# Second layer's query weights requested one gather earlier, and their spare products dealt in four pieces

## The chip, the cores and the metric

One core of one Trainium2 chip runs the kernel. The metric is the device time of one execution in microseconds (us), given as the median of several runs. Engines are named as the profile names them: PE (TensorE), DVE (VectorE), ACT (ScalarE), POOL (GpSimd) and SP (SyncE).

## The reference

Two transformer layers run over 256 context tokens and 256 latent tokens of width 1024, all in float32. Each layer has a token mixer (latent attention in the first, grouped-query attention with normalised queries and keys in the second) and then a channel mixer that fetches, for each token and each of 8 heads, the 16 best of 16,384 experts. Context tokens leave after the first layer; the result is the RMS-normalised latent stream. Cut to what the change touches:

```python
def gqa_project(h, w_qkv, q_norm, k_norm):
    q, k, v = jnp.split(h @ w_qkv, [1024, 1280], axis=-1)
    q = rmsnorm(q.reshape(b, n, 2, 4, 128), q_norm)
    k = rmsnorm(k.reshape(b, n, 2, 128), k_norm)
    ...
def peer_ffn(h, w_query, sub_k1, sub_k2, u_tab, v_tab):
    ...
        a = gelu(einsum('td,thkd->thk', tc, u_tab[ec]))
        return einsum('thk,thkd->td', gc * a, v_tab[ec])
```

## The kernel before, in words

The 512 tokens are four chunks of 128: 0 and 1 are context, 2 and 3 latent. The expert layer is a stream of 768 steps, 16 for each of 48 units (a unit is one head of one chunk); steps 0 to 511 belong to the first layer (`FIRST` is 32 units), 512 to 767 to the second. In a step POOL issues one gather (L667): 128 rows of 8 KB, one expert's u and v for each token, 1 MB into one of some 15 slots of the tile `arena`. DVE multiplies the u part with the token and sums (`dots`, L2140), ACT makes the gelu (L1528) and a scaled diagonal for each step (L1535), and PE adds the diagonal times the v part into four banks (L1282 in `combine`; the last two steps of a chunk in `last_products`, L1255). `slots_free` counts pairs of steps whose v part PE has read; a slot is used again when its count is reached. A table, `place`, gives each step its slot: steps 500 and 501 lie in slots 10 and 11, step 509 in 7, 510 in 8 and 511 in 9.

All other work is dealt into this stream by hand. Each engine runs one list of instructions in program order and waits on semaphores that others raise. Chunks 0 to 2 have their second-layer keys and values made early, in the stream. What is left between step 511 and step 512 is the function `second_layer` of each engine: chunk 3's last output is added, normalised (`z_rows`, L1711, on ACT), transposed on PE (`mix_transposes`, L688), scaled into the tile `hT` in eight copies, four on ACT (L1717) and four on DVE (L2195), and multiplied with the key and value weights (`last_rows`, L1100). The queries of chunk 2, whose `hT` is ready long before, are made in two products of eight steps each (`query_rows`, L1108): number 3 with half 0 of the query weights, number 5 with half 1. A step is one product of a 128x128 and a 128x512 piece; the profile shows it as two rows. The queries and the keys are then squared and normalised (`raw_squares`, L1727, ACT), turned (DVE, L2211 to L2228) and transposed (`turned_transposes`, L1116); the attention (L1129 and after) needs the transposed keys, and ACT's exponentials come behind its squares of number 5.

Number 5 serves as filling: its steps are put on PE where PE would wait for another engine. In the kernel before there are three pieces, of two, two and four steps.

SP issues the weight loads. Both halves of the query weights go into freed slots, half 0 (2 MB) into 10 and 11, half 1 into 7 and 8. SP waits for the landing of the last gather of the first layer, then for the half's slots (L569), and issues the half (L570):

```python
                final = FIRST * TOPK - 1
                sp.wait_ge(gathered[self.place[final]], 16 * self.turn[final])
                for i in range(2):
                    sp.wait_ge(slots_free, self.last_holder(((10, 11), (7, 8))[i]) // 2 + 1)
                    sp.dma_start(self.w_q_half[i], d["w_qkv"][:, i]).then_inc(w_q_loaded[i], 16)
```

The third part of the same matrix, the key and value weights, is loaded in the same way and size much earlier, at L556.

Of the kernel before, what the change touches and what calls it, by code (L numbers as in the profile page):

```python
# [14 lines left out]
KD = D // P  # L15
# [12 lines left out]
TOPK = 16  # L28
# [14 lines left out]
FIRST = H * NC  # L43
# [36 lines left out]
class Kernel:  # L80
# [4 lines left out]
    def sem(self, name):  # L85

        self.names += 1
        handle = self.nc.alloc_semaphore(name=f"{name}_{self.names}")
        self.phase_sems.append(handle)
        return handle  # L90
# [30 lines left out]
    def hT_at(self, k, at, width):  # L121

        part = at // CTX
        return self.hT[part][:, k, at - part * CTX:at - part * CTX + width]
# [138 lines left out]
    def trunk(self):  # L263
# [81 lines left out]
        gathered = [sem(f"gathered{i}") for i in range(16)]  # L345
# [91 lines left out]
        def raw_of(i):  # L437

            what = RAW[i]
            keys = not isinstance(what, str)  # L440
            chunk = what if keys else 2 if what[0] == "q" else 3
            return keys, chunk, GKV if keys else 4
# [7 lines left out]
        with nc.Block() as block:  # L450
            @block.sync
            def _(sp):
# [108 lines left out]
                for j in range(8, 2 * H):  # L561
                    job(j)
                    if j == 12:
                        sp.wait_ge(evac_done, 2)
                        sp.dma_start(self.gate_f, self.mod_row(0, LAT, G_F)).then_inc(gate_lat_loaded, 16)
                final = FIRST * TOPK - 1
                sp.wait_ge(gathered[self.place[final]], 16 * self.turn[final])
                for i in range(2):
                    sp.wait_ge(slots_free, self.last_holder(((10, 11), (7, 8))[i]) // 2 + 1)  # L569
                    sp.dma_start(self.w_q_half[i], d["w_qkv"][:, i]).then_inc(w_q_loaded[i], 16)  # L570
# [101 lines left out]
            def _(pe):  # L672
# [11 lines left out]
                def transposes(c, src, banks, done):  # L684
                    for q in range(2):
                        for k in range(4):
                            kk = 4 * q + k
                            last = nc.tensor.transpose(banks[q][:, k * P:(k + 1) * P], src[:, c * D + kk * P:c * D + (kk + 1) * P], ident[:])  # L688
                        last.then_inc(done, 1)
# [394 lines left out]
                def mix_transposes(c):  # L1084

                    pe.wait_ge(z_ready, c + 1)
                    transposes(c, h, (bank[6], bank[7]), zt_done)
# [9 lines left out]
                def last_rows(cols, b):  # L1097

                    for k in range(KD):
                        last = nc.tensor.matmul(b[:, cols], hT_at(k, MIX_TO[3], P), self.w_kv[:, k, cols], start=(k == 0), stop=(k == KD - 1))  # L1100
                    last.then_inc(raw_done, 1)

                def query_rows(i, half, ks=range(KD)):

                    c = raw_of(i)[1]
                    pe.wait_ge(w_q_loaded[half], 16)
                    for k in ks:
                        last = nc.tensor.matmul(bank[RAW_BANK[i]][:], hT_at(k, MIX_TO[c], P), self.w_q_half[half][:, k, :], start=(k == 0), stop=(k == KD - 1))  # L1108
                    if ks[-1] == KD - 1:
                        last.then_inc(raw_done, 1)  # L1110

                def turned_transposes(i):

                    pe.wait_ge(turned, i + 1)
                    for j in range(raw_of(i)[2]):
                        last = nc.tensor.transpose(bank[TURN_BANK[i]][:, j * P:(j + 1) * P], raw_temps(i)[2][:, j, :], ident[:])  # L1116
                    last.then_inc(ptr_done, 1)
# [45 lines left out]
                def g_attention(first, between):  # L1163

                    for u in range(H + 3):
                        if u < H:
                            g_scores(first + u)
                        if u in between:
                            between[u]()
                        if 1 <= u <= H:  # L1170
                            g_transposes(first + u - 1)
                        if 2 <= u < H + 2:
                            g_values(first + u - 2)
                        if u >= 3 and first == 0:
                            g_out(u - 3)
# [11 lines left out]
                def second_layer():  # L1187

                    query_rows(3, 0)
                    pe.wait_ge(ptr_copied, 3)  # L1190
                    mix_transposes(3)
                    query_rows(5, 1, range(0, 2))
                    pe.wait_ge(zt_copied, 8 * NC)
                    last_rows(slice(0, GKV * P), bank[RAW_BANK[4]])
                    pe.wait_ge(acc_copied, 4 * NC)
                    pe.wait_ge(acc_free, NC)
                    last_rows(slice(GKV * P, 2 * GKV * P), bank[1])
                    turned_transposes(3)
                    query_rows(5, 1, range(2, 4))
                    turned_transposes(4)  # L1200
                    query_rows(5, 1, range(4, KD))
                    pe.wait_ge(ptr_copied, 5)
                    pe.wait_ge(gv_copied, NC)
                    g_attention(0, {3: lambda: turned_transposes(5)})
                    query_rows(6, 0)
                    pe.wait_ge(hf_ready, NC + 1)
                    transposes(2, h, (bank[2], bank[3]), ft_done)
                    pe.wait_ge(ft_copied, 10)
                    first_query(0, 0, 1)
                    pe.wait_ge(keys_loaded, 256)  # L1210
                    pe.wait_ge(q_copied, 19)
                    score(0, self.keys).then_inc(sc_done, 1)
                    turned_transposes(6)
                    query_rows(7, 1)
                    first_query(1, 0, 1)
                    pe.wait_ge(q_copied, 20)
                    pe.wait_ge(tops_done, 17)
                    pe.wait_ge(ptr_copied, 7)

                    def next_score():  # L1220
                        score(1, keys_next).then_inc(sc_done, 1)

                    def tops_taken():
                        pe.wait_ge(tops_done, 18)

                    def first_group():
                        pe.wait_ge(o_copied, 3 * H + 2)
                        combine(FIRST, 0)

                    def second_group():  # L1230
                        late_out(0, 0, 3)
                        combine(FIRST, 1)

                    g_attention(H, {0: next_score, 2: lambda: turned_transposes(7), 4: first_group, 5: tops_taken, 7: second_group})
                    late_out(0, 3, 5)
                    combine(FIRST, 2)
                    late_out(0, 5, H)
                    late_out(1)
                    combine(FIRST, 3)
                    pe.wait_ge(hf_ready, NC + 2)  # L1240
                    transposes(3, h, (bank[6], bank[7]), ft_done)
                    pe.wait_ge(ft_copied, 12)
                    third_job()
# [1315 lines left out]
```

## Time and profile before

| | us |
|---|---|
| median of three runs | 2374.59 (2373.09 to 2376.26) |
| the profiled execution's own time | 2372.36 |
| its span | 2370.6 |
| PE busy | 1636.6 (69%) |
| DVE busy | 1553.1 (66%) |
| ACT busy | 850.6 (36%) |
| POOL busy | 929.8 (39%) |
| DMA moved | 928.41 MB, mean 392 GB/s |

The span runs from the first to the last recorded instruction; the run's time has 1.76 us around it. Busy shares are means over a span of several hundred stages, so they do not say what bounds any one of them. The change lies between the layers, at 1575 to 1612 us, and is read from the chain of waits and the order of time there.

### The profile page before, as it was taken

The page shows a single profiled execution, that of the slowest core. Times are in us where ns is not written, and L with a number is a line of the kernel's source. Part 1 is how long each engine was busy: PE and PEld are TensorE (multiplying, and loading weights), DVE is VectorE, ACT ScalarE, POOL GpSimd, SP SyncE. Part 2 cuts the span into 40 slices and gives each one's busy share as a digit, 9 for nine tenths or more (in the row PEclk, how much of TensorE's full clock was granted, in tenths as well). Part 3 has the DMA queues.
Part 4 walks back from the last instruction along what each step waited for, and adds up shares of the span by engine and source line. Part 5 has one row for each costly group of instructions (what it writes and reads, how often), then busy time and mean ns, then how long its engine had stood idle before and what let it go on. Part 6 is the DMA issues. An engine that isn't in the chain of part 4 may idle for free.

```text
span 2370.6 us, 27264 instructions
## 1 busy us (share of the span) xinstructions
PE 1636.6 (69%) x9141; PEld 716.2 (30%) x9141; DVE 1553.1 (66%) x3642; ACT 850.6 (36%) x2538; POOL 929.8 (39%) x832
## 2 busy tenths in 40 slices
PE   7997887767776666768655555679787755545654
PEld 3654543323333223323111111125453311111111
DVE  1226667887766667777777666554868877766554
ACT  2223444345443333443423433233423332332322
POOL 1112343544343444544444444410343544444441
PEclk8999998988888788988777877689998987777677
DMA  9997999999999999999999999982699999999996
GB/s 400 381 360 289 356 389 419 420 421 418 421 421 419 418 418 420 419 420 420 419 420 409 421 421 421 420 337 82 259 385 418 420 421 421 421 421 421 422 421 254
DMA packets 140156, 928.41 MB, mean 392 GB/s; under 512 B 17120, under 2 KB 23040, under 8 KB 33264
## 3 DMA queue, kind: packets, MB, share of 16 engines
q0 software_dynamic: 112816, 807.16, 82.6%
q1 hardware_dynamic: 27056, 119.50, 12.6%
q8 instruction: 72, 1.18, 0.2%
q14 instruction: 68, 0.56, 0.1%
q10 hardware_dynamic: 144, 0.01, 0.0%
HBM read 925.46 MB, written 1.15 MB: 391 GB/s over the span
## 4 chain that ended last, share of the span: by engine, by line
DMA 46%; PE 26%; DVE 15%; issue 5%; ACT 4%; POOL 3%; SPq 0%; POOLq 0%; DVEq 0%; ACTq 0%
DMA arena<-in_uv,small 44%; PE bank L1282 11%; DVE arena L2140 7%; PE bank L728 3%; POOL arena L667 3%; PE bank L693 2%; ACT aux L1535 2%; PE bank L150 1%; PE bank L1108 1%; PE bank L714 1%; PE bank L875 1%; DMA arena<-in_ada 1%; DVE aux L2062 1%; PE bank L705 1%; PE bank L1159 1%
## 5 line engine op out<-in xcount | busy, mean ns | idle before, releaser
L1282 PE MATMUL bank<-arena,aux 64*64 64x512 f32 x6016 | 962.5, 789 | 648.3 <-ACT aux L1535 609.5
L667 POOL DMA_INDIRECT arena<-in_uv,small x764 | 893.9, 1170 | 1240.3 <-PE bank L1282 896.6
L2140 DVE CUSTOM_DVE_ANT_0 arena<-arena,h 128x1024 f32<-128x1024 f32 x764 | 920.6, 1224 | 498.4 <-DMA arena<-in_uv,small 467.3
L1282 PEld LDWEIGHTS bank<-arena,aux 64*64 64x64 f32 x6016 | 273.6, 176 | 1284.6 <-ACT aux L1535 728.6
L1528 ACT ACTIVATE small<-small 128x4 f32<-128x4 f32 (+2 forms) x198 | 40.5, 205 | 1167.3 <-DVE small L2140 1167.3
L1519 ACT ACTIVATE aux<-small 128x64 f32<-128x64 f32 x768 | 204.4, 336 | 11.3 <-issue 2.6
L1535 ACT ACTIVATE aux<-aux,small 128x64 f32<-128x64 f32 x768 | 204.9, 336 | 6.8 <-ACT small L1528 0.5
L728 PE MATMUL bank<-hT,aux 128*128 128x256 f32 (+1 forms) x752 | 163.7, 374 | 5.0 <-DMA aux<-in_w_query 2.6
L728 PEld LDWEIGHTS bank<-hT,aux 128*128 128x128 f32 x752 | 134.1, 197 | 48.5 <-issue 27.7
L1491 ACT ACT_TABLE_LOAD x67 | 86.0, 1283 | 1.2
L2140 DVE DVE_READ_ACCUMULATOR2_ANT small<- 128x1 f32 x768 | 63.0, 82 | 0.0
L145 POOL DMA_DIRECT2D mod_rows<-aux x24 | 12.4, 522 | 125.0 <-DVE aux L1927 78.0
L1508 ACT ACT_TABLE_LOAD x47 | 60.3, 1283 | 0.8
L150 PE MATMUL bank<-arena,aux 128*32 128x512 f32 x288 | 39.3, 659 | 15.6 <-DMA arena<-in_ada 9.3
L693 PE MATMUL bank<-arena,hT 128*128 128x384 f32 x128 | 45.9, 519 | 3.5 <-ACT hT L1388 3.0
L2060 DVE MAX8 aux<-bank 128x8 f32<-128x128 f32 x84 | 25.0, 297 | 30.9 <-PE bank L736 17.6
L714 PE MATMUL bank<-arena 128*128 128x256 f32 x192 | 44.8, 383 | 0.0
L714 PEld LDWEIGHTS bank<-arena 128*128 128x128 f32 x192 | 35.8, 190 | 11.0 <-issue 3.7
L2004 DVE TENSOR_TENSOR aux<-bank,aux 128x256 f32<-128x256 f32 x16 | 6.8, 425 | 48.2 <-ACT aux L1412 39.9
L2089 DVE TENSOR_TENSOR aux<-small 128x512 f32<-128x512 uint32 x46 | 31.7, 690 | 2.9
L693 PEld LDWEIGHTS bank<-arena,hT 128*128 128x128 f32 x128 | 25.9, 205 | 23.5 <-ACT hT L1388 4.1
L2091 DVE TENSOR_TENSOR aux<-aux,small 128x512 f32<-128x512 f32 x46 | 31.8, 692 | 1.6
(262 smaller groups left out, 1555.2 us busy)
## 6 DMA issues: line engine op xcount, KB each, us to landing
arena<-in_ada SPq DMA_DIRECT2D x36, 1024.0 KB, 10.3
aux<-in_w_query SPq DMA_DIRECT2D x43, 512.0 KB, 7.9
arena<-in_uv,small POOLq DMA_INDIRECT x764
arena<-in_w_head SPq DMA_DIRECT2D x16, 512.0 KB, 10.0
hT<-in_ada SPq DMA_DIRECT2D x7, 1024.0 KB, 8.7
arena<-in_w_qkv SPq DMA_DIRECT2D x3, 2048.0 KB, 8.3
h<-in_ada SPq DMA_DIRECT2D x5, 1024.0 KB, 12.9
arena<-in_w_o SPq DMA_DIRECT2D x4, 1024.0 KB, 9.8
```

The lines of the kernel that those rows point to most:

```text
L150: last = self.nc.tensor.matmul(bank[s * Q:(s + 1) * Q, :], cs[:, k, :], weights[:, 2 * s:2 * s + 2, :], start=(k == 0), stop=(k == KD - 1))
L667: nc.gpsimd.indirect_dma_start(out=slot_at(pos), out_offset=None, in_=d["uv"][unit // FIRST], in_offset=bass.IndirectOffsetOnAxis(ap=self. ...
L693: last = nc.tensor.matmul(b[:, 0:HALF], hT_at(k, c * P, P), self.w_in[half][:, k, :], start=(k == 0), stop=(k == KD - 1))
L714: last = nc.tensor.matmul(b[:, half * 256:half * 256 + 256], wq_head[:, k, half * P:half * P + P], cT[:, k, at:at + 256], start=(k == 0), ...
L728: last = nc.tensor.matmul(Q_BANK[:, side * 256 + at:side * 256 + at + width], weights[:, k, :], hT_at(k, lo, width), start=(k == 0), stop= ...
L1282: last = nc.tensor.matmul(bank[2 * r + m][out:out + 64, :], self.dg[rr, (s + o) % 8, :], slot_at(at)[rr, cols], start=first, stop=False)
L1491: nc.scalar.activation(self.warm, self.iota[:, 0:1], ACT.Gelu).then_inc(warmed, 1)
L1508: nc.scalar.activation(self.gate[:, m % 4, :], self.top, ACT.Exp, bias=self.nb, accum_out=self.es).then_inc(gate_done, 1)
L1519: last = nc.scalar.mul(self.gid[:, k, :], self.ident2, self.gate[:, m % 4, g * GRP + k:g * GRP + k + 1])
L1528: nc.scalar.activation(self.w[:, n % 2, ks], self.a[:, n % 2, ks], ACT.Gelu).then_inc(gelu_done, 1)
L1535: nc.scalar.mul(self.dg[:, s % 8, :], self.gid[:, k % GRP, :], self.w[:, n % 2, k:k + 1]).then_inc(diag_ready, 1)
L2140: last = nc.vector.tensor_tensor_reduce(out=slot_at(at)[:, 0:D], in0=slot_at(at)[:, 0:D], in1=h[:, c * D:(c + 1) * D], scale=1.0, scalar=0 ...
```

## The change

SP waits for gather 510 in place of gather 511 before it issues half 0. The wait of half 1 on slot 8 (step 510) stays as it is. On PE, number 5's filling becomes four pieces of two steps: a piece stands ahead of the transposes of chunk 3, which was behind them, and the pieces behind it each stand one place earlier.

```diff
-                final = FIRST * TOPK - 1
-                sp.wait_ge(gathered[self.place[final]], 16 * self.turn[final])
+                late = FIRST * TOPK - 2
+                sp.wait_ge(gathered[self.place[late]], 16 * self.turn[late])
                 for i in range(2):
                     sp.wait_ge(slots_free, self.last_holder(((10, 11), (7, 8))[i]) // 2 + 1)
                     sp.dma_start(self.w_q_half[i], d["w_qkv"][:, i]).then_inc(w_q_loaded[i], 16)
...
                     query_rows(3, 0)
+                    query_rows(5, 1, range(0, 2))
                     pe.wait_ge(ptr_copied, 3)
                     mix_transposes(3)
-                    query_rows(5, 1, range(0, 2))
+                    query_rows(5, 1, range(2, 4))
                     pe.wait_ge(zt_copied, 8 * NC)
                     last_rows(slice(0, GKV * P), bank[RAW_BANK[4]])
                     pe.wait_ge(acc_copied, 4 * NC)
                     pe.wait_ge(acc_free, NC)
                     last_rows(slice(GKV * P, 2 * GKV * P), bank[1])
                     turned_transposes(3)
-                    query_rows(5, 1, range(2, 4))
+                    query_rows(5, 1, range(4, 6))
                     turned_transposes(4)
-                    query_rows(5, 1, range(4, KD))
+                    query_rows(5, 1, range(6, KD))
```

PE from the first query product to the key rows, before; `w_q_loaded0` and `w_q_loaded1` are the landings of the two halves, `z_ready` is the normalised output (a matmul row here is one step):

```order
L1108 MATMUL bank<-arena,hT 128x512 [waits w_q_loaded0_134]
L1108 MATMUL bank<-arena,hT 128x512 x7
L688 MATMUL bank<-ident,h 128x128 [waits z_ready_143,ptr_copied_153]
L688 MATMUL bank<-ident,h 128x128 x7
L1108 MATMUL bank<-arena,hT 128x512 [waits w_q_loaded1_135]
L1108 MATMUL bank<-arena,hT 128x512
L1100 MATMUL bank<-arena,hT 128x256 [waits zt_copied_145]
```

The same place on PE in the changed kernel:

```order
L1108 MATMUL bank<-arena,hT 128x512 [waits w_q_loaded0_134]
L1108 MATMUL bank<-arena,hT 128x512 x7
L1108 MATMUL bank<-arena,hT 128x512 [waits w_q_loaded1_135]
L1108 MATMUL bank<-arena,hT 128x512
L688 MATMUL bank<-ident,h 128x128 [waits z_ready_143,ptr_copied_153]
L688 MATMUL bank<-ident,h 128x128 x7
L1108 MATMUL bank<-arena,hT 128x512 [waits w_q_loaded1_135]
L1108 MATMUL bank<-arena,hT 128x512
L1100 MATMUL bank<-arena,hT 128x256 [waits zt_copied_145]
```

Two steps and a wait for half 1 stand ahead of the transposes now, and two steps still stand behind them. Next, PE from the turned query transposes to the first score, before:

```order
L1116 MATMUL bank<-ident,aux 128x128 x3
L1108 MATMUL bank<-arena,hT 128x512 [waits w_q_loaded1_135]
L1108 MATMUL bank<-arena,hT 128x512
L1116 MATMUL bank<-ident,h 128x128 [waits turned_151]
L1116 MATMUL bank<-ident,h 128x128
L1108 MATMUL bank<-arena,hT 128x512 [waits w_q_loaded1_135]
L1108 MATMUL bank<-arena,hT 128x512 x3
L1129 MATMUL bank<-arena 128x512 [waits gv_copied_154,ptr_copied_153]
```

And in the changed kernel:

```order
L1116 MATMUL bank<-ident,aux 128x128 x3
L1108 MATMUL bank<-arena,hT 128x512 [waits w_q_loaded1_135]
L1108 MATMUL bank<-arena,hT 128x512
L1116 MATMUL bank<-ident,h 128x128 [waits turned_151]
L1116 MATMUL bank<-ident,h 128x128
L1108 MATMUL bank<-arena,hT 128x512 [waits w_q_loaded1_135]
L1108 MATMUL bank<-arena,hT 128x512
L1129 MATMUL bank<-arena 128x512 [waits gv_copied_154,ptr_copied_153]
```

Two steps have gone from the place between the turned key transposes and the first score.

## Rows read from the trace of the kernel before

**Rows 1.** The page: shares of the chain of waits by engine, whole span.
```profile
DMA 46%; PE 26%; DVE 15%; issue 5%; ACT 4%; POOL 3%; SPq 0%; POOLq 0%; DVEq 0%; ACTq 0%
```

**Rows 2.** Busy time by window, second layer: PE, PEld, DVE, ACT, POOL, clock, DMA share, GB/s.
```profile
1756.00:1900.00 144.00, 105.07 (x673) 57.95 (x668) 117.09 (x330) 45.59 (x143) 70.45 (x57) 0.92 1.02 419
```

**Rows 3.** The chain of waits between the layers, pieces: start us, us, what.
```profile
1578.12 7.34 DMA arena<-in_w_qkv
1585.50 7.15 PE bank L1108 x16
...
1594.01 1.28 DVE hT L2195 x4
...
1595.34 7.17 PE bank L1100 x32
...
1605.48 3.45 PE bank L1108 x8
```

**Rows 4.** Order of time on DVE, dots of gathers 510 and 511: start, us, instruction.
```profile
1575.67 1.23 DVE L2140 CUSTOM_DVE_ANT_0 arena<-arena,h 128x1024 f32<-128x1024 f32 x1 [1.23 <-DMA arena<-in_uv,small]
...
1578.13 1.23 DVE L2140 CUSTOM_DVE_ANT_0 arena<-arena,h 128x1024 f32<-128x1024 f32 x1 [1.22 <-DMA arena<-in_uv,small]
```

**Rows 5.** Busy time by window around the last gathers, columns as in rows 2.
```profile
1566.00:1568.00 2.00, 0.00 (x0) 0.00 (x0) 1.04 (x2) 0.00 (x0) 0.00 (x0) 1.00 1.02 426
...
1570.00:1577.00 7.00, 5.24 (x32) 1.48 (x32) 3.70 (x6) 1.99 (x9) 0.00 (x0) 0.76 0.07 30
1577.00:1579.00 2.00, 1.19 (x12) 0.51 (x16) 0.87 (x1) 0.96 (x4) 0.00 (x0) 1.00 0.02 8
```

**Rows 6.** Order of time on PE, last expert products to the filling.
```profile
1560.50 5.08 PE L1282 MATMUL bank<-arena,aux 64*64 64x512 f32 x32 [3.30 <-ACT aux L1535]
...
1579.58 2.38 PE L1255 MATMUL bank<-arena,aux 64*64 64x512 f32 x16
...
1592.47 1.04 PE L688 MATMUL bank<-ident,h 128*128 128x128 f32 x8
1593.34 1.88 PE L1108 MATMUL bank<-arena,hT 128*128 128x512 f32 x4
```

**Rows 7.** One line, L570: its two DMA issues and their times to landing.
```profile
L570 SPq DMA_DIRECT2D arena<-in_w_qkv x2: 328/328/328, 1578.1 to 1582.0; - x2
...
DMA to landing us min/median/max: 7.3/8.3/9.3
```

**Rows 8.** Order of time on POOL: the second layer's first gather.
```profile
1669.17 0.94 POOL L667 DMA_INDIRECT arena<-in_uv,small  x1 [108.73 <-DVEq L2123]
```

**Rows 9.** Order of time on SP: the key and value weights, 2 MB.
```profile
739.97 0.33 SPq L556 DMA_DIRECT2D arena<-in_w_qkv  x1
```

**Rows 10.** DMA, 740 to 743, then 744 to 750 (GB/s in 40 slices; packets, MB, share).
```profile
q0 software_dynamic: 173, 1.24, 100.1%
...
GB/s 218 437 819 546 328 55 382 382 928 546 328 55 273 492 601 874 328 55 218 492 655 765 437 0 218 437 710 546 655 55 218 437 765 492 437 218 328 492 710 492
...
q1 hardware_dynamic: 110, 1.80, 70.6%
q0 software_dynamic: 110, 0.81, 32.3%
```

**Rows 11.** Order of time on ACT: last diagonal, z rows, copy of turned keys.
```profile
1579.63 0.35 ACT L1535 ACTIVATE aux<-aux,small 128x64 f32<-128x64 f32 x1
...
1590.23 1.15 ACT L1711 ACTIVATE h<-x,small 128x1024 f32<-128x1024 f32 x1 [0.23 <-DVE small L2189]
...
1605.52 0.37 ACT L1749 COPY arena<-bank 128x256 f32<-128x256 f32 x1 [1.95 <-PE bank L1116]
```

**Rows 12.** Busy time by window, start of the attention, columns as in rows 2.
```profile
1616.00:1618.00 2.00, 2.00 (x10) 2.00 (x11) 1.86 (x6) 1.25 (x3) 0.00 (x0) 0.50 0.00 0
```

**Rows 13.** The chain of waits: eight value products, early and later in the attention.
```profile
1616.98 1.45 PE bank L1148 x8
...
1628.35 0.89 PE bank L1148 x8
```

## The prediction

> **What bounds the kernel now.** I read the chain of waits for the whole span first. DMA ends last on 46% of it, PE on 26%, DVE on 15% [rows 1]: long stretches are paced by the gathers, and between the two layers there is a stretch of PE, DVE and ACT handing work to each other. In the second layer, from 1756 us on, the DMA engines are busy throughout and move 419 GB/s [rows 2]; a gather that starts earlier there ends earlier, so time won between the layers should reach the end whole. What happens before 1756 us decides.
>
> The chain around the change comes next [rows 3]. The last gather (511) lands at 1578.1 us. Then comes a DMA, arena<-in_w_qkv, 7.34 us; then the first query product (16 rows of L1108 are 8 steps); then the late z copies on DVE; the key and value rows (L1100) from 1595.34; and the last four steps of the second query product from 1605.48, which ACT then squares. What the reader is to see: nothing of the first layer's output stands in this chain between 1578.12 and 1592.5. The weights are what PE waits for, and then PE's order.
>
> Third, the gathers' landings, which are the starts of the DVE dots that wait for them: 510 at 1575.67 and 511 at 1578.13, so one gather of 1 MB per 2.46 us [rows 4].
>
> Fourth, what the DMA engines do meanwhile. Until 1568 us they move 426 GB/s; from 1570 to 1577 their share is 0.07, with 30 GB/s [rows 5]. 0.07 of sixteen is about one engine: fifteen have finished, and one alone still works off its sixteenth of the last gathers (64 KB of each, 8 pieces of 8 KB, so 2.46 / 8 = 0.31 us a piece). From 1577 to 1579 it is 8 GB/s, 16 KB, two pieces, 0.6 us of work in 2 us.
>
> **The change, part by part.**
>
> *The request.* Half 0 of the weights also waits for the slots of gathers 500 and 501, whose products are among those from 1560.50 to 1565.6 [rows 6], so the gather alone sets it. It goes out 2.46 us earlier, at 1575.66. Half 1 keeps its other wait, the slot of gather 510, which the last closing products free: issued at 1582.0, landed 9.3 us later, at 1591.3, against 7.3 us for half 0 [rows 7]. No issue moves past another on SP, and nothing on SP waits for half 0 alone; POOL has issued 511 by then and issues nothing until 1669.17 [rows 8].
>
> How much earlier half 0 lands, g, is bounded by 2.46 us above (the issue), if the slow engine does not matter. It does: half 0 is whole only when its slowest sixteenth is. That engine must finish gather 511 as before, but then has the load's pieces in hand, where before it idled for 2 - 0.6 = 1.4 us of 1577 to 1579 [rows 5]. I take g = 1.4, the row nearest to the case; the lower end is 0.2 (first rival). Half 0 then lands at 1585.45 - 1.4 = 1584.05.
>
> *What gather 511 pays.* The trace has one load of this size beside gathers, issued at 739.97 [rows 9]. No piece of it shows in 740 to 743; in 744 to 750 the load and the gathers move 110 pieces each, 1.80 and 0.81 MB, and the bandwidth beats about once in 0.93 us, which is 0.62 + 0.31 us, one 16 KB piece and one 8 KB piece in turn [rows 10]. So each piece of gather 511 left when the load's pieces arrive may wait 0.62 us. With data from about 1 us after the issue (before, nothing but the gather's two pieces moved until 1579 [rows 5]), some three are left: 0 to 1.9 us late. The cover: gather 511's diagonal is ready at 1579.63 + 0.35 = 1579.98, but PE starts the closing products at 1579.58 and spends half their 2.38 us, to 1580.77, on 510 [rows 6, 11]. That hides 0.8 us, so the closing, half 1's issue and the output's path are at most 1.1 us later. The output's z rows end at 1590.23 + 1.15 = 1591.38 [rows 11], at worst 1592.5; that is still ahead of PE, below.
>
> *PE's order.* Four steps take 3.45 us, so two take 1.72 [rows 3]. From 1585.50 PE needs 6.97 us for the first query product (the transposes start at 1592.47), 0.87 for the transposes, then two steps, 1.72, to 1595.06, and stands until 1595.34, since the DVE copies end at 1594.01 + 1.28 [rows 3, 6]. Now the sequence to the key rows is 6.97 + 1.72 + 0.87 + 1.72 = 11.28 us without that stop: ACT no longer squares the query product between the transposes and its copies, since the product ends before the z rows do. PE begins at 1584.05, the transposes at 1592.74 (z rows there since 1591.38 to 1592.5), the key rows at 1584.05 + 11.28 = 1595.33: where they were. The new wait ahead of the transposes is for half 1. PE comes to it at 1591.02. Half 1 lands at the earliest at 1582.0 + 7.3 = 1589.3, at the latest at the old 1591.3, or by the queue's pace (1591.3 - 1585.45 = 5.85 us behind half 0) at 1589.9. Cost 0, at the worst 0.3 us; behind the wait stand the transposes, and behind those both copying engines.
>
> *What is saved at the end.* Behind the second turned transposes (key chunk) two steps stand instead of four: -1.72 us. Nothing else is late there: ACT's copy of the turned keys, which the scores need, ends at 1605.52 + 0.37 = 1605.89 [rows 11], and two steps from 1605.48 end at 1607.2.
>
> Sum: with half 0 earlier by g, the key rows move by 1.44 - g and the end by that less 1.72, which is -(g + 0.28). With g = 1.4: **-1.7 us**. ACT's squares, the exponential's table load and the attention behind them follow, and through them the second layer's first gather. The profiled execution took 2372.36 us (span 2370.6 and 1.76 around it), 2.2 below the median of the three runs, 2374.59; on its own basis the sum gives 2370.7, against the median 2372.9. What a measurement here can tell from no change is about 0.2%, 4.75 us.
>
> **Rivals.**
>
> *The load starts late.* Beside gathers its first piece came over 3 us after the issue [rows 9, 10], on quiet engines under 1. If all sixteen start at 3.2 us, g is 2.46 - 2.2 = 0.2 and the gain 0.5: 2374.1. Against it: fifteen engines are idle at 1575.66. Chance 0.20.
>
> *The load goes ahead of the last gather.* If the slow engine takes its whole share of half 0 first, 128 KB or two gathers' time, 4.92 us, gather 511 lands 4.92 late; less the 0.8 hidden, closing, half 1 and z rows come 4.1 later. Closing ends at 1586.07, the first product at 1593.04, half 1 lands at 1586.1 + 7.3 = 1593.4, z rows end at 1595.5, the key rows begin at 1595.5 + 0.87 + 1.72 = 1598.1: 2.75 later, less 1.72, **+1.0**: 2375.6. It turns to a loss where gather 511 is more than 3.9 us late. The beat of 0.93 us speaks against it [rows 10], since a share at a stretch would show none. By the Trainium skill (DMA: Bandwidth & Descriptors, section Queues, rings and completion order) each DMA engine goes round its queues a packet at a time, a whole packet being typically about nine to seventeen descriptors. By that rule the eight pieces of an engine's share could pass together, and the sum would be +1.0 where the row's piece-for-piece gives -1.7; the row is a whole-core view and no proof for one engine. Chance 0.10.
>
> *More than the sum.* PE stands still before the attention, and its clock is then granted at 0.50, the 1.2 GHz level [rows 12]; eight value products take 1.45 us there against 0.89 at 2.4 GHz, 0.56 us more [rows 13], and twice that, 1.1 us, is my estimate with the transposes in front. An earlier start can miss or lengthen that: 1.1 either way. With it gone, or g = 2.46, the gain is 2.7 to 2.8: 2371.8. Chance 0.12; the same fall lengthened by as much leaves 0.6 and counts with the first rival's time, 0.05.
>
> **How the numbers follow.** Forecast 0.50, the rivals 0.20, 0.10, 0.12 and 0.05; 0.03 for something unseen. Likeliest 2372.9. The cases run from 2371.8 to 2375.6; the three runs of the kernel before lie up to 1.7 from their median, so I take 2370.6 to 2375.7. Every case lies within 4.75 us of 2374.59, so faster by over 0.2% has 0.04, slower 0.04, and no change that can be told 0.92: the forecast is a small gain below what is measured.
>
> **What would show it.** In the changed profile: half 0 issued at the landing of gather 510 and landed 8.4 us later (9.6 would be the first rival); the DVE dot of gather 511 starting 2.5 to 4.4 us after that of 510 (over 6 is the second rival); no idle PE between the two query pieces and the transposes beyond 0.3 us; the key rows some 19.7 us after gather 510's landing, as before; two steps, 1.7 us, between the second turned transposes and the scores; and the first second-layer gather 1.7 us nearer to gather 510's landing than the 93.5 us of before. If that holds and the whole is not faster, the loss is behind 1669 us and the statement on saturated DMA engines is wrong.

## The result, and the profile after

| | before | after |
|---|---|---|
| median of 22 runs each, us | 2370.94 (2366.28 to 2376.27) | 2367.14 (2362.54 to 2371.89) |
| ratio | | 0.9982, 95% interval 0.9976 to 0.9989 |
| profiled execution, us (span) | 2372.36 (2370.6) | 2363.62 (2361.9) |

The change gains 4.3 us by the ratio, 2.6 to 5.7 by its interval. The forecast was a gain of 1.7 and a time of 2372.9, between 2370.6 and 2375.7; the time lies below that range. Of the 5.8 us between forecast and result, 3.65 are the base: the kernel before comes out at 2370.94 over 22 runs, not at 2374.59 as over three. The other 2.1 are a gain that was put too low (3.8 between the medians, against 1.7).

Lines of PE stand one higher in the changed kernel from L1256 on (L1282 is L1283, L1255 is L1256), and those of ACT and DVE are one higher too. All times below are read from the landing of gather 510, which is the start of its DVE dot, since what comes before it differs by several microseconds between executions of one kernel.

DVE from 1568 us in the profile after, the dots of gathers 510 and 511 (start, duration, then the idle time ahead and what ended it):

```profile
1568.72 1.23 DVE L2141 CUSTOM_DVE_ANT_0 arena<-arena,h 128x1024 f32<-128x1024 f32 x1 [1.23 <-DMA arena<-in_uv,small]
...
1571.19 1.23 DVE L2141 CUSTOM_DVE_ANT_0 arena<-arena,h 128x1024 f32<-128x1024 f32 x1 [1.24 <-DMA arena<-in_uv,small]
```

Gather 511 follows in 2.47 us, as it did before [rows 4]. It pays nothing. The view of SP's line for the two halves:

```profile
L570 SPq DMA_DIRECT2D arena<-in_w_qkv x2: 327/328/328, 1568.7 to 1576.4; - x2
DMA to landing us min/median/max: 7.4/7.6/7.7
```

Half 0 goes out when 510 lands and needs about 7.4 us, like the 7.3 of before [rows 7], not 8.4. PE in order of time:

```profile
1570.87 3.02 PE L1283 MATMUL bank<-arena,aux 64*64 64x512 f32 x16 [2.03 <-ACT aux L1536]
1573.64 2.60 PE L1256 MATMUL bank<-arena,aux 64*64 64x512 f32 x16
1576.20 7.13 PE L1108 MATMUL bank<-arena,hT 128*128 128x512 f32 x16
1584.08 1.98 PE L1108 MATMUL bank<-arena,hT 128*128 128x512 f32 x4 [0.75 <-DMA arena<-in_w_qkv]
1586.28 1.06 PE L688 MATMUL bank<-ident,h 128*128 128x128 f32 x8 [0.21 <-ACT h L1712]
...
1598.80 1.88 PE L1108 MATMUL bank<-arena,hT 128*128 128x512 f32 x4
1600.52 1.88 PE L1129 MATMUL bank<-arena 128*128 128x512 f32 x4
```

PE does not stand still ahead of the first query product here; it comes straight from the closing products. The predicted sign of the two steps between the turned transposes and the scores holds: 1.72 us, from 1598.80 to 1600.52. The closing products are slow, and the window says why (PE busy, then the other engines, then PE's granted clock, DMA share, GB/s):

```profile
1572.00:1574.00 2.00, 2.00 (x16) 0.76 (x12) 0.43 (x2) 0.55 (x2) 0.00 (x0) 0.50 0.94 401
```

They ran at the 1.2 GHz level, so the output came late, and the chain of waits after goes through the output where the weights stood before [rows 3]:

```profile
1568.72 1.23 DVE arena L2141
...
1570.87 3.02 PE bank L1283 x16
1573.89 2.41 PE bank L1256 x14
...
1584.99 1.16 ACT h L1712
1586.14 0.14 issue
1586.28 1.06 PE bank L688 x8
```

Here the scores begin 31.80 us behind the landing of 510 and the second layer's first gather goes out at 92.42; in the profiled execution of before these are 33.08 and 93.50. That is 1.1 to 1.3 us, too little for the whole. The experiments had to say what one pair of executions could not.

### The profile page after: what moved, and what is told of

It is laid out like the page before. It is cut to its first block, busy times and chain, and to the rows that moved or that the text cites. A ratio compares the mean times of both kernels' runs of the same rounds, so it can differ in the third digit from the quotient of the medians.

```text
span 2361.9 us, 27264 instructions
## 1 busy us (share of the span) xinstructions
PE 1629.2 (69%) x9141; PEld 713.2 (30%) x9141; DVE 1552.4 (66%) x3642; ACT 850.5 (36%) x2538; POOL 914.3 (39%) x832
## 4 chain that ended last, share of the span: by engine, by line
DMA 47%; PE 26%; DVE 15%; issue 5%; ACT 4%; POOL 3%; SPq 0%; POOLq 0%; DVEq 0%; ACTq 0%
DMA arena<-in_uv,small 45%; PE bank L1283 11%; DVE arena L2141 7%; PE bank L728 3%; POOL arena L667 3%; PE bank L693 2%; ACT aux L1536 2%; PE bank L150 1%; PE bank L714 1%; PE bank L875 1%; DVE aux L2063 1%; DMA arena<-in_ada 1%; PE bank L705 1%; PE bank L1159 1%; ACT small L1529 1%
## 5 line engine op out<-in xcount | busy, mean ns | idle before, releaser
L1283 PE MATMUL bank<-arena,aux 64*64 64x512 f32 x6016 | 957.3, 785 | 650.3 <-ACT aux L1536 610.3
L667 POOL DMA_INDIRECT arena<-in_uv,small x764 | 878.3, 1150 | 1245.8 <-PE bank L1283 913.9
L1283 PEld LDWEIGHTS bank<-arena,aux 64*64 64x64 f32 x6016 | 272.8, 175 | 1281.5 <-ACT aux L1536 728.9
L2092 DVE TENSOR_TENSOR aux<-aux,small 128x512 f32<-128x512 f32 x46 | 31.8, 691 | 1.6
L2093 DVE TENSOR_REDUCE small<-aux 128x32 f32<-128x512 f32 x46 | 31.5, 686 | 1.6
```

The costliest lines, as they stand in the source:

```text
L667: nc.gpsimd.indirect_dma_start(out=slot_at(pos), out_offset=None, in_=d["uv"][unit // FIRST], in_offset=bass.IndirectOffsetOnAxis(ap=self. ...
L1283: last = nc.tensor.matmul(bank[2 * r + m][out:out + 64, :], self.dg[rr, (s + o) % 8, :], slot_at(at)[rr, cols], start=first, stop=False)
```

## The experiments

The table has every profiled execution of the two unedited kernels, in us. All but the first column and the last two count from the landing of gather 510. "Product" is the first query product (16 rows of L1108; for the changed kernel, where 20 rows often stand in one piece of 8.85 us, that is 7.13 without the 1.72 us of the last four).

| execution | 510 lands | product starts | product | scores | first gather of layer two | from there to the end | span |
|---|---|---|---|---|---|---|---|
| before, first | 1575.67 | 9.83 | 7.13 | 33.08 | 93.50 | 701.43 | 2370.6 |
| e8_before_again | 1574.43 | 9.89 | 8.83 | 34.83 | 95.26 | 700.01 | 2369.7 |
| e11_before_third | 1574.74 | 9.85 | 8.58 | 34.55 | 94.98 | 701.08 | 2370.8 |
| f1_before | 1572.84 | 9.83 | 7.13 | 33.08 | 93.50 | 698.86 | 2365.2 |
| f3_before | 1571.85 | 9.76 | 8.58 | 34.45 | 94.87 | 699.08 | 2365.8 |
| mean of before | 1573.9 | 9.83 | 8.05 | 34.00 | 94.42 | 700.1 | 2368.4 |
| after, first | 1568.72 | 7.48 | 7.13 | 31.80 | 92.42 | 700.76 | 2361.9 |
| e7_after_again | 1572.56 | 7.37 | 7.13 | 30.25 | 90.68 | 699.16 | 2362.4 |
| f2_after | 1572.12 | 7.90 | 7.13 | 30.77 | 91.20 | 700.18 | 2363.5 |
| f4_after | 1576.07 | 7.45 | 7.13 | 31.79 | 92.84 | 699.99 | 2368.9 |
| mean of after | 1572.4 | 7.55 | 7.13 | 31.15 | 91.79 | 700.0 | 2364.2 |

**e1_request: the request alone.** The edit is the SP part of the diff, with PE's order as before:

```diff
-                final = FIRST * TOPK - 1
+                late = FIRST * TOPK - 2
```

> The earlier request alone, the filling dealt as before (2, 2, 4 steps). Theory A (the load is not slowed by the gather it runs beside, so half 0 lands about 2.4 us earlier against gather 510's landing, and the prediction's own sum with g = 2.4 in place of 1.4 holds): the first query product ends 16.9 us to 14.5 us behind gather 510's landing, the transposes then wait for the z rows (15.7 us behind it), the key rows start 1.0 to 1.4 us earlier against that landing, four steps still stand ahead of the scores: gain 1.0 to 1.4 us. Rival B (the measured 4 us come from what lies ahead of gather 510 or from the place of the code, not from the change): gather 510's landing moves by several us and the stage behind it by under 0.5. Rival C (the second layer gives it): from the first second-layer gather to the end is over 1.5 us shorter than in the kernel before.

The ratio is 0.9988 (0.9978 to 0.9997). PE in order of time:

```profile
1579.83 7.13 PE L1108 MATMUL bank<-arena,hT 128*128 128x512 f32 x16 [1.16 <-DMA arena<-in_w_qkv]
1588.23 1.06 PE L688 MATMUL bank<-ident,h 128*128 128x128 f32 x8 [1.27 <-ACT h L1711]
```

Gather 510 landed at 1572.37, so the product starts at 7.46: the request alone gives all of the earlier start. Then PE waits 1.27 us for the output, which is the place where the deal puts two steps of 1.72. Scores at 31.82, 1.26 us nearer than in the first execution of before; 1.0 to 1.4 was expected.

**e2_deal: the deal alone.** The PE part of the diff, with the request as before:

```diff
                     query_rows(3, 0)
+                    query_rows(5, 1, range(0, 2))
                     pe.wait_ge(ptr_copied, 3)
```

> The new deal of the filling alone (2, 2, 2, 2), half 0 requested at the last gather's landing as before. Theory A: half 0 lands as before, 9.8 us behind gather 510's landing; the key rows come 1.4 us later, the scores 0.3 us earlier: gain 0.3 us, not measurable. Rival B: the total falls by 2 us or more though the stage from gather 510's landing to the scores does not shrink.

The ratio is 0.9997 (0.9986 to 1.0007): no difference that can be told. The product starts at 9.87, its clock held, and the scores begin at 32.75, 0.33 us nearer than in the two executions of before whose clock held too. The sum had 0.28 for this. PE in order of time, a closing group and the product:

```profile
1573.19 3.64 PE L1283 MATMUL bank<-arena,aux 64*64 64x512 f32 x16 [2.00 <-ACT aux L1536]
...
1580.92 8.85 PE L1108 MATMUL bank<-arena,hT 128*128 128x512 f32 x20 [2.33 <-DMA arena<-in_w_qkv]
```

So slow closing products come without the earlier request too, and here they cost nothing: PE waits 2.33 us for the weights all the same, and not for the output behind them.

**e3_sooner: the request two gathers earlier still.** Half 0 is asked for at the landing of 508.

```diff
-                late = FIRST * TOPK - 2
+                late = FIRST * TOPK - 4
```

> The change with half 0 requested at the landing of gather 508 in place of 510, two gathers sooner still. Theory A: nothing more is won, since PE reaches the first query product only behind the closing products (6.3 to 7.5 us behind gather 510's landing) and the transposes wait for the z rows: within 0.5 us of the change itself. If the load does slow the gathers that it runs beside (the prediction's second rival), gathers 509 to 511 land more than 2.47 us apart, and the closing products and z rows move back by as much. Rival B says nothing of it.

The ratio is 1.0001 (0.9991 to 1.001): the gain is gone, where theory A expected to stay within 0.5 us of the change, and what it named as the second rival came true for 510 and 511. The dots of gathers 508 to 511 on DVE:

```profile
1569.50 1.23 DVE L2141 CUSTOM_DVE_ANT_0 arena<-arena,h 128x1024 f32<-128x1024 f32 x1 [1.20 <-DMA arena<-in_uv,small]
...
1577.01 1.23 DVE L2141 CUSTOM_DVE_ANT_0 arena<-arena,h 128x1024 f32<-128x1024 f32 x1 [3.83 <-DMA arena<-in_uv,small]
...
1581.92 1.23 DVE L2141 CUSTOM_DVE_ANT_0 arena<-arena,h 128x1024 f32<-128x1024 f32 x1 [3.68 <-DMA arena<-in_uv,small]
```

The first is 508; 509 comes 2.44 us later, 510 5.07 after that, 511 4.91 after 510. Against 2.46 a gather, 510 and 511 pay 2.6 and 2.45 us, 5.06 in all, and that is the whole share of the slow engine, 4.92 us, which the second rival named for the change itself. The DMA queues from 1577 to 1580 us (q1 carries the load, q0 the gathers; packets, MB, share):

```profile
q1 hardware_dynamic: 3, 0.05, 3.8%
q0 software_dynamic: 3, 0.02, 1.9%
```

In each of these three microseconds one packet of 16 KB and one of 8 KB pass: the two queues of the slow engine take turns piece by piece, at the beat of some 0.93 us of before [rows 10]. By the two delays, at 0.62 us a load piece, some four of the eight pieces went among those of 510 and four among those of 511. By the Trainium skill (DMA: Bandwidth & Descriptors, section Queues, rings and completion order) an engine drains a whole packet, typically nine to seventeen descriptors, from one queue before it turns to the next. If the engine's eight load pieces went as one such packet, 510 alone would pay 4.92 us and 511 nothing; 2.6 and 2.45 speak against that here. A packet of the profile is one piece here; whether it is also a packet in the page's sense, no row shows.

**e4_slots: half 1 no longer waits for the closing products.** It is given two slots that are free earlier, and the first half of the output weights takes its old ones.

```diff
-        self.w_q_half = [v(A, 2 * D * at, KD, 512) for at in (10, 7)]
+        self.w_q_half = [v(A, 2 * D * at, KD, 512) for at in (10, 2)]
...
-        start = (9, 6, 0, 1, 10, 11, 7, 8) * 2 + (9, 6, 0, 1, 2, 3, 4, 5, 12, 13, 14)
+        start = (9, 6, 0, 1, 10, 11, 2, 3) * 2 + (9, 6, 0, 1, 7, 8, 4, 5, 12, 13, 14)
```

> The change with half 1 of the query weights in slots 2 and 3 (free when gather 510 lands) and the first half of the output weights in slots 7 and 8 in its place; the second layer's ring takes them in the order that follows. Theory A: half 1 is issued with half 0 and lands about 5.3 us behind it, 12.7 us behind gather 510's landing, before PE asks for it, so PE's 0.75 us wait between the two query pieces is gone; the transposes then wait for the z rows alone, and the key rows start 0 to 0.7 us earlier than in the change: 0 to 0.7 us better. If PE's order rather than the weights binds, no change.

The ratio is 0.9992 (0.9981 to 1.0003). Both halves go out within 0.8 us, half 1 lands 13.2 us after its issue, and PE waits 1.25 us for ACT's output in place of half 1. The first closing group was slow again, 3.55 us; scores at 31.81. The wait for half 1 that shows in the profile after is no loss of its own: the output is what PE would wait for there.

**e5_warm and e6_before_warm: PE kept busy between the last groups.** Dummy transposes stand between the closing groups, in the changed kernel and in the one before:

```diff
+                        if n == FIRST - 1 and g in (0, 1, 2):
+                            rehearse(bank[7], 6 if g == 2 else 16)
```

> The change with products of the identity by itself, into an unused bank, put in PE's waits behind the first three groups of the last first-layer unit (16, 16 and 6 of them; they add nothing to the result). Theory A2 (what holds the change back in its profile is PE's clock, which stands at half while the closing products run, so that the z rows end 17.4 us behind gather 510's landing instead of 15.7): the closing products take 2.0 and 2.4 us as in the kernel before, the transposes start 16.2 us behind gather 510's landing instead of 17.6, the scores 30.4 us behind it instead of 31.8, against 33.1 in the kernel before; total gain over the kernel before 2.5 to 3 us. Rival B2 (the clock is not what delays the z rows): the scores stay at 31.8 though the closing products are fast.

> The kernel before with the same added products. Theory A2: its profile had fast closing products already, so the scores stay at 33.1 us behind gather 510's landing and the total moves by less than 1 us on average (in those executions where the clock stood at half, by up to 0.7). Rival B2: no change at all.

The ratios are 0.9989 (0.998 to 0.9997) and 0.9999 (0.999 to 1.0008). In e5_warm the closing groups take 1.95 and 2.40 us and the scores begin at 30.28, as in the best execution of the change; but its first gather goes out at 92.09, 61.8 us behind the scores where the executions of before need 60.4, and the total is no better than the change. PE's granted clock in the two-microsecond windows from 1610 us, at the start of the attention (third number from the end), shows the difference:

```profile
1610.00:1612.00 2.00, 1.51 (x7) 1.51 (x8) 1.93 (x5) 0.87 (x4) 0.00 (x0) 0.50 0.00 0
1612.00:1614.00 2.00, 2.00 (x9) 1.48 (x8) 1.83 (x7) 0.77 (x3) 0.00 (x0) 0.50 0.00 0
1614.00:1616.00 2.00, 2.00 (x8) 1.38 (x7) 1.29 (x3) 0.03 (x1) 0.00 (x0) 0.50 0.00 0
```

It stands at the 1.2 GHz level for over 6 us, against some 3 in the executions of before. In e6_before_warm the dummies lie ahead of PE's stop, the stop is 3.38 us, the query product takes 8.83 us, and the scores begin at 34.63, not at the expected 33.1.

**e7_after_again and e8_before_again: both kernels once more, on one chip.**

> The changed kernel once more. Theory A2: half 0 lands 7.4 us behind gather 510's landing, gather 511 lands 2.47 us behind it, the scores start 30.4 us behind it if the closing products run at full clock and 31.8 if not; gather 510's own landing moves by several us against the first profile, as nothing of the change is ahead of it. Total gain 2 to 3 us. Rival B (the change also shortens what lies ahead of gather 510): its landing is again near 1568.7 us.

> The kernel before once more, for the spread of its own profile. Theory A2: scores 33.1 us behind gather 510's landing with closing products at full clock, up to 33.8 without; gather 510 lands anywhere in 1568 to 1577 us. Rival B: gather 510 lands near 1575.7 us again, some 5 us later than in the changed kernel.

The ratios are 0.9978 (0.9969 to 0.9987) and 0.9998 (0.9989 to 1.0007). PE in order of time, e8_before_again, and its granted clock in the two windows from 1584 us (third number from the end):

```profile
1584.32 8.83 PE L1108 MATMUL bank<-arena,hT 128*128 128x512 f32 x16 [3.60 <-DMA arena<-in_w_qkv]
```

```profile
1584.00:1586.00 2.00, 1.68 (x2) 0.79 (x3) 1.82 (x3) 0.22 (x2) 0.00 (x0) 0.60 1.00 344
1586.00:1588.00 2.00, 2.00 (x4) 0.84 (x3) 1.10 (x1) 0.81 (x1) 0.00 (x0) 0.54 0.93 385
```

Behind a stop of 3.60 us most of the first four microseconds run at the 1.2 GHz level, and the product takes 8.83 us, not 7.13; so the scores begin at 34.83, though 33.1 was expected with closing products as fast as these. The profile the forecast was made on has the same stop of 3.5 us and yet a clock of 1.00 there. The chain of waits of e7_after_again at the same place, and its clock:

```profile
1572.55 7.34 DMA arena<-in_w_qkv
1579.89 0.04 issue
1579.93 8.85 PE bank L1108 x20
1588.79 0.87 PE bank L688 x8
1589.66 1.72 PE bank L1108 x4
1591.38 6.92 PE bank L1100 x32
```

```profile
1580.00:1582.00 2.00, 2.00 (x5) 0.99 (x6) 1.90 (x4) 1.96 (x3) 0.00 (x0) 1.00 0.85 303
1582.00:1584.00 2.00, 2.00 (x6) 0.86 (x5) 1.83 (x2) 0.35 (x2) 0.00 (x0) 1.00 0.96 410
```

The stop is 1.06 us, the clock holds, twenty rows take 8.85 us, and PE runs from the weights to the key rows without a gap. Between these two executions the scores come nearer by 34.83 - 30.25 = 4.58 us: 2.52 from the start of the product (9.89 to 7.37), 0.28 from the deal, 1.7 from the clock (8.83 to 7.13), 4.50 together. By the Trainium skill (TensorE: Matmul & The Clock Gate, section Part 1: The HAM clock gate) a monitor sets the clock by how busy PE has just been. The fall behind the stop of 3.60 us agrees with that; that the clock held behind a stop of 3.5 us in the first profile is seen in the rows alone.

**e9_before_hold and e10_after_hold: the stop filled.** Twelve dummy transposes ahead of the first query product in the kernel before (e9), and ahead of the first value products of the attention in the changed one (e10).

```diff
+                    rehearse(bank[7], 12)
```

> The kernel before with 12 products of the identity by itself, into an unused bank, put between the closing products and the first query product, where PE waits some 3.5 us for half 0; they add nothing to the result. Theory A3 (in most executions of the kernel before the granted clock falls to half in that wait and the first query product takes 8.8 us in place of 7.1; the change shortens the wait to 1.1 us and so keeps the clock): the first query product takes 7.1 us, the scores start 33.1 us behind gather 510's landing in place of 34.8, and the total is 1 to 1.7 us below the kernel before, though the half still lands as late. Rival B3 (the 8.8 us have another cause, such as the weights' own arrival): the product still takes 8.8 us and the total stays.

> The change with 12 such products in the wait of 2.9 us at the start of the attention, behind the second score, where PE's clock falls to half in all profiles so far. Theory A3: the first transposes and value products of the attention run at full clock (eight value products in 0.9 us in place of 1.4 to 1.6), and the second layer's first gather comes up to 1 us sooner behind the scores than 60.4 us. Rival B3 (the exponentials on ACT and the sums on DVE set this stretch): the products are faster and the first gather comes no sooner.

The ratios are 1.0001 (0.999 to 1.0012) and 0.9977 (0.9967 to 0.9987). In e9 the stop shrinks to 0.69 us and the product takes 7.13 us, but half 0 took 8.6 us to land in that execution, so the scores begin at 34.35. The first gather goes out 61.82 behind them, with a clock fall at the attention as long as in e5_warm. The total shows no gain, and this run does not decide whether the clock's share reaches it. In e10 the half came late as well (8.7 us), and in the changed kernel the clock fell:

```profile
1582.47 10.55 PE L1108 MATMUL bank<-arena,hT 128*128 128x512 f32 x20 [2.44 <-DMA arena<-in_w_qkv]
```

The value products of the attention, by the view of their line (min, median, max ns), in the profile after and then in e10_after_hold:

```profile
L1148 PE MATMUL bank<-arena x64: 273/275/422, 1608.5 to 1634.4; 128*128 128x128 f32 x64
```

```profile
L1148 PE MATMUL bank<-arena x57: 272/275/275, 1614.7 to 1640.0; 128*128 128x128 f32 x57
```

Seven of the 64 records are missing in the second. The slow first products are gone, yet the first gather went out 60.42 us behind the scores, as without it, which is what rival B3 said. In e2_deal and f2_after the clock did not fall there at all, without dummies, and the figures are 60.42 and 60.43. So the fall of some 3 us in the executions of before [rows 12, 13], 60.4 as well, costs nothing; an earlier one (f4_after, 61.05) or a longer one (e5_warm and e9_before_hold, 61.8) goes with a later gather.

**e11_before_third, f1_before, f2_after, f3_before, f4_after: one execution each of the unedited kernels,** for the table above.

> The kernel before a third time, for one more look at the first query product. Theory A3: with PE idle 3.4 to 3.6 us ahead of it, it takes 8.8 us more often than 7.1 (so far: 7.1 once, 8.8 twice, once of these with products added further ahead). Rival B3 says nothing of it.

> The kernel before, one more look. Theory A3: half 0 lands 9.8 us behind gather 510's landing, PE has stood idle 3.4 to 3.6 us, the first query product takes 8.6 to 8.8 us and the scores start 34.5 to 34.9 us behind that landing; 33.1 in the rarer execution whose clock holds.

> The changed kernel, one more look. Theory A3: half 0 lands 7.4 us behind gather 510's landing, PE has stood idle about 1.1 us, the first query product and the two steps behind it take 8.7 us at full clock and the scores start 30.3 us behind that landing; 31.8 where the closing products meet half clock, 33.3 where the half lands 1.3 us late.

> As f1_before. If both hold their clock (7.1 us), theory A3's claim that it mostly falls is wrong, and the second part of the extra gain is open again.

> As f2_after. If both start their scores at 31.8 us or later, the mean gain of this stretch is nearer to 2 than to 4 us and the total's 4 us would need another source.

Their times are 2372.55, 2366.96, 2365.25, 2367.61 and 2370.74 us. For the product of before 8.6 to 8.8 us was expected, or the rarer 7.1: e11 and f3 had the first, f1 the second. For the change scores at 30.3 were expected, and 31.8 with slow closing products: f2 had 30.77, its half landing 0.5 late, and f4 had 31.79. The clock of the first query product had fallen in three of the five executions of before and in none of the four of the change.

## Why the prediction was wrong

The direction was right, and the request and the deal work where the forecast said. The base and the size of the request were wrong, the clock ahead of the query product was missing from the sum, and PE waited for the output where no wait was forecast. Of the miss of 5.8 us the base makes 3.65: the sum was taken from 2374.59, the median of three runs, and 22 runs have 2370.94.

**The request (g).** The step that failed is "I take g = 1.4": the slow engine must first finish gather 511 and so lets half 0 land late. The 1.4 us are the idle time of that engine up to 1579 us, where the window ends; no piece of the load had moved by then [rows 5], so they were a lower end and not a size. Half 0 lands as soon after its issue as before, some 7.4 us in six of the eight executions with this request (7.9 in f2, 8.7 in e10), 7.2 to 7.4 in seven of the eight with the request of before (8.6 in e9). The product starts 2.3 us sooner in the mean, 2.4 in most. An estimate from these rows, not seen piece by piece: the slow engine's eight load pieces need 8 times 0.62 us, 4.96 us; behind 511, 2.46 us after the issue, they end at 7.4. The whole load needs 7.3 in any case, at the pace of the other engines. The late start just fits into slack that the slow engine had, and that slack is what the step left out. The upper bound of 2.46 was the value to take; the sum g + 0.28 would have been 2.7. The rival "More than the sum" named this case, with a chance of 0.12.

**Gather 511** was said to be 0 to 1.9 us late, 0.8 of it covered. It is not late at all (2.47 us). Both facts fit one reading, which is argued and not shown: the slow engine first passes what it has in hand, here all that is left of 511, and takes the load's pieces behind it. In e3_sooner, with three gathers left, the turns began some 3 us after the issue, as in [rows 9, 10], and 510 and 511 paid 5.06 us. So the whole share of the second rival is paid there and not in the change, and the late first piece of the first rival is seen on a busy engine only.

**The clock ahead of the query product** is a term that the sum did not have. The forecast took 6.97 us for that product from one execution, where the clock had held; in three of five it takes 8.6 to 8.8. The rival on the clock looked at the attention start, 25 us later, where a fall that is gone gives nothing (60.43 in f2_after) and a longer one, put at 1.1, goes with 1.4 (e5_warm). The change cuts the stop from 3.5 us to between nothing and 1.6, and in its four executions the clock then holds. In the mean that is 8.05 - 7.13 = 0.9 us. How often the clock falls is not shown by so few: e10_after_hold is the changed kernel up to its scores, there the half came late and the clock fell, and with it as a fifth the mean is 0.6. Nor does the stop's length alone decide: the two executions of before in which the clock held behind the same 3.5 us are those whose 32 rows of L1282 ahead of the last 16 took 5.2 us, against 5.8 to 6.1 in the other three.

**The key rows and the output's path.** Said: 19.7 us behind the landing of 510, no stop ahead of the transposes over 0.3. Measured: 18.65 in e7_after_again without a stop, 20.18 in the profile after with 0.75 and 0.21. Where the closing products run at half clock (two of four executions of the change), the output ends late and PE waits for it; the scores then begin near 31.8, not 30.3. The closing products were fast in all five executions of before; in e2_deal they were slow, and the stop for the weights, with the two steps put behind the product, covered it. That is the next thing late: 1.5 us in two of four executions, 0.75 in the mean.

**The end and the deal.** The two steps moved gave 0.33 in e2_deal against 0.28 said.

**The sum.** Over the means of the table: 2.3 from the request, 0.3 from the deal, 0.9 from the clock, less 0.75 for the closing products, 2.7; measured 2.85 at the scores and 94.42 - 91.79 = 2.6 at the first gather of the second layer; the 0.2 between them lie in the profile after and f4_after, where the clock fell sooner at the attention start. With e10_after_hold (scores at 33.31) as a fifth execution of the change the gain at the scores is 2.4. From there to the end the two kernels need the same in the mean, 700.1 and 700.0 us (single executions 698.9 to 701.4), which agrees with the statement that time won between the layers reaches the end whole. The predicted first gather, 1.7 us nearer than 93.5, is met by the mean of 91.79, but by luck: 93.5 is an execution of before whose clock held, and the gain on the mean is 2.6.

**What stays open.** 2.6 us is the lower end of the interval of the total, 2.6 to 5.7, and e7_after_again gives the total again as 5.2 (3.1 to 7.4). The other 1.5 us of the difference in mean span (2368.4 to 2364.2) lie ahead of gather 510, which lands at 1571.85 to 1575.67 in the kernel before and at 1568.72 to 1576.07 in the changed one. No instruction that the change moves runs there, and with such a spread nine executions cannot tell 1.5 us from nothing; with e1, e2, e9 and e10, whose edits also act only behind that landing, sorted by their request, the difference is 1.1. Whether part of the total comes from there was not settled.

**The range** was too narrow for its base: three runs lay within 1.7 us of their median, 22 runs lie up to 5.3 from theirs, which is 3.65 lower. With the right g the forecast on the base of 2374.59 would still have missed. That no change would be told from the base, held at 0.92, failed as well: 22 runs of each tell 4.3 us from nothing, though it is below the 4.75 that the forecast took as the limit.

## What to carry to other kernels

Before a load is moved ahead of the last transfers, ask two things of the slowest DMA engine: which transfers it still holds when the load's first piece comes, and how much slack its own share of the load has; here a request with one gather still to land cost nothing and one with three still to land cost a whole share. Take the duration of a product behind a stop from several executions, since a clock that held in one may have fallen in the next, and price a shortened stop with the clock it may save. When one wait goes, the work it covered (here the closing products at half clock) is the next to show.

## What the runs showed of the hardware that was not expected

- Behind stops of 3.38 to 3.60 us the granted clock of PE fell in four executions (e8, e11 and f3 of the kernel before, and e6) and held in two (the first profile and f1), at the same place; it fell once behind 2.44 (e10) and held behind 2.33 (e2), 1.60 (f2) and less.
- At the start of the attention the clock stayed at the 1.2 GHz level for some 3 us in most executions, for over 6 in e5 and e9, and did not fall in e2 and f2; the second layer's first gather came 60.4 to 61.1, 61.8 and 60.4 us behind the scores.
- A load and a gather in the queues of one busy DMA engine take turns piece for piece, by count and not by bytes: 3 and 3 packets in 3 us, 0.05 and 0.02 MB (e3_sooner).
- A load of 2 MB takes 7.3 to 7.4 us on quiet engines and beside a gather that one engine still works off; in three of sixteen executions it takes 7.9 to 8.7 (f2, e9 and e10).
